# A kernel with a rebuilt opening: x in four transfers, sums of squares on TensorE, projection units ahead of the memory units

**Profile.** One profiled execution on the slowest core, in us unless ns is written; L12 is line 12 of the kernel. 1 busy time (PEld: TensorE's weight loads), 2 busy tenths in 40 slices (PEclk: granted clock), 3 DMA queues, 4 the chain that ended last, 5 costly groups with the idle time before them and its releaser, 6 DMA issues.

```text
span 2270.4 us, 32867 instructions
## 1 busy us (share of the span) xinstructions
PE 2129.6 (94%) x11670; PEld 1714.6 (76%) x11670; DVE 1186.0 (52%) x1862; ACT 851.5 (38%) x1516; POOL 778.0 (34%) x336
## 2 busy tenths in 40 slices
PE   3889999989899999899979999999999989999997
PEld 2768788768688888768757888888877667888886
DVE  6476977762533332289964333323677864333323
ACT  3333442433432332275543232322366643323221
POOL 2632332404244444300114444444411114444442
PEclk8989999999999999999989999999999999999999
DMA  3311211203233332211113333322200003333332
GB/s 120 102 56 42 63 38 40 64 2 120 66 101 92 101 102 98 70 56 47 56 28 93 93 101 92 129 93 87 71 20 19 28 22 92 100 92 101 102 102 75
DMA packets 43652, 168.98 MB, mean 74 GB/s; under 512 B 4848, under 2 KB 4912, under 8 KB 43056
## 3 DMA queue, kind: packets, MB, share of 16 engines
q1 hardware_dynamic: 43056, 163.59, 23.6%
q10 hardware_dynamic: 512, 4.24, 0.5%
HBM read 165.72 MB, written 2.10 MB: 74 GB/s over the span
## 4 chain that ended last, share of the span: by engine, by line
PE 79%; DVE 11%; issue 5%; ACT 4%; POOL 1%; DMA 1%; DVEq 0%; ACTq 0%; POOLq 0%; SPq 0%
PE bank L288 21%; PE bank L289 21%; PE bank L290 21%; PE bank L745 2%; PE bank L2010 2%; PE bank L1965 1%; DVE act_q L1019 1%; POOL WL L253 1%; PE bank L1507 1%; PE bank L1509 1%; PE bank L1508 1%; ACT Pr L2067 1%; PE bank L1991 1%; DVE ACC L415 1%; PE bank L314 1%
## 5 line engine op out<-in xcount | busy, mean ns | idle before, releaser
L253 POOL TENSOR_TENSOR WL<-raw,WR 128x1024 fp32r<-128x1024 f32 (+2 forms) x274 | 713.0, 2602 | 1031.1 <-ACT WR L249 1026.5
L288 PE MATMUL bank<-XR,WR 128*128 128x512 f32 x1528 | 616.6, 404 | 28.6 <-DVE XL L444 19.5
L290 PE MATMUL bank<-XR,WL 128*128 128x512 f32 x1528 | 597.4, 391 | 0.0
L289 PE MATMUL bank<-XL,WR 128*128 128x512 f32 x1528 | 597.1, 391 | 0.0
L249 ACT ACTIVATE WR<-raw 128x1024 fp32r<-128x1024 f32 (+2 forms) x230 | 256.0, 1114 | 781.3 <-PE bank L290 772.2
L288 PEld LDWEIGHTS bank<-XR,WR 128*128 128x128 f32 x1528 | 288.5, 189 | 103.8 <-issue 33.6
L288 PE MATMUL bank<-MR,WR 128*128 128x512 f32 (+1 forms) x856 | 338.2, 395 | 13.6 <-DVE ML L1678 6.1
L289 PEld LDWEIGHTS bank<-XL,WR 128*128 128x128 f32 x1528 | 288.7, 189 | 65.2 <-issue 8.3
L290 PEld LDWEIGHTS bank<-XR,WL 128*128 128x128 f32 x1528 | 288.1, 189 | 61.0
L289 PE MATMUL bank<-ML,WR 128*128 128x512 f32 (+1 forms) x856 | 333.1, 389 | 0.0
L290 PE MATMUL bank<-MR,WL 128*128 128x512 f32 (+1 forms) x856 | 333.0, 389 | 0.0
(11 more groups left out here) (303 smaller groups left out, 2451.9 us busy)
## 6 DMA issues: line engine op xcount, KB each, us to landing
raw<-w SPq DMA_DIRECT2D x224, 512.0 KB, 3.5
raw<-w SPq DMA_DIRECT2D x48, 704.0 KB, 4.1
raw<-w SPq DMA_DIRECT2D x16, 384.0 KB, 3.1
hT<-xT SPq DMA_DIRECT2D x1, 2048.0 KB, 7.8
hT<-xT ACTq DMA_DIRECT2D x1, 2048.0 KB, 8.0
out<-Y SPq DMA_DIRECT2D x8, 256.0 KB, 2.0
memT<-memT ACTq DMA_DIRECT2D x1, 1024.0 KB, 7.5
phi<-phi ACTq DMA_DIRECT2D x1, 1024.0 KB, 6.4
```

The source lines that it names most:

```text
L253: nc.gpsimd.tensor_tensor(WL[:, here], raw[:, here], WR[:, here].bitcast(F32), ALU.subtract).then_inc(weight_split, 1)
L288: nc.tensor.matmul(into, wr, xr(k0 + k), start=start, stop=False)
L289: nc.tensor.matmul(into, wr, xl(k0 + k), start=False, stop=False)
L290: mm = nc.tensor.matmul(into, wl, xr(k0 + k), start=False, stop=stop)
```

**Old kernel.**

| | before |
|---|---|
| median of 3 runs (lowest, highest) | 2270.2 us (2270.14, 2271.83) |
| the profiled execution, its span | 2272.19 us, 2270.4 us |
| TensorE matmul busy over the span | 2129.6 us (94%) |
| VectorE, ScalarE, GpSimd busy | 1186.0, 851.5, 778.0 us |
| granted TensorE clock, mean | 0.972 of full speed |

**Reference program.**

```python
def first_block(x, mem, ...):
    mem_n = rms_norm(mem, mem_norm)
    u = rms_norm(h, norm_pre_mix[layer])
    y_mix, q_mem = gdn_branch(u @ gdn_w_in[j], gdn_conv[j], gdn_a_log[j], gdn_dt_bias[j], gdn_out_norm[j])
    mem_k, mem_v = jnp.split(mem_n @ w_mem_kv[layer], 2, axis=-1)
    y_mem = memory_attention(q_mem, mem_k, mem_v)
    y = jnp.concatenate([y_mix, y_mem], axis=-1) @ w_out[layer]
...
def gdn_branch(proj, conv_w, a_log, dt_bias, out_norm):
    qkv, z, a, b, q_mem = jnp.split(proj, ...)
    qkv = jax.nn.silu(causal_dwconv(qkv, conv_w))
    q, k, v = jnp.split(qkv, [GDN_KW, 2 * GDN_KW], axis=-1)
    o = gated_delta_rule(...)   # chunkwise: decays, a triangular solve per chunk, a scan over chunks
    o = rms_norm(o, out_norm) * jax.nn.silu(split_heads(z, GDN_HEADS).astype(jnp.float32))
```

**Patch.** The six projection units of the first pair become a segment of their own ahead of the memory units. x is loaded in four transfers, the parameters behind it, the constant table behind the gate unit's weights. TensorE adds the squares of x, with a matrix of ones that VectorE sets. Gate unit and first projection unit are interleaved. The memory's norm lies between the projection units, and its keys and values behind them. Inside the pairs, VectorE's scaling of q by the decays, the triangular mask on the scores (pT) and the low part of the output move from ahead of the levels into or behind them. At the end of two segments ScalarE splits the next segment's first weights before the norm's root and not behind it.

```diff
-    ("heads", 8, 1), ("mem", 8, 8), ("gdn", 8, 36), ("out1", 6, 16), ("in1", 8, 44), ("down1", 11, 16),
+    ("heads", 8, 1), ("rows", 8, 6), ("mem", 8, 8), ("gdn", 8, 30), ("out1", 6, 16), ("in1", 8, 44), ("down1", 11, 16),
...
+        def squares_start(act, name):
+            src, w = START[name][:2]
+            for n in range(DT):
+                if name == "x" and n % (DT // X_PARTS) == 0:
+                    act.wait_ge(x_loaded[n // (DT // X_PARTS)], 16)
+                square_tile(act, name, n, n % 2, cols(src, n, w), w)
+        def highs_start(act, name, first, end):
+            _, w, _, tmp, dr, dl = START[name]
+            for n in range(first, end):
+                split_normed(act, None, name, n, dr[:, n], dl[:, n], cols(tmp, n % 2, w))
+        def x_scalar(act):
+            act.wait_ge(eps_set, 1)
+            functions(ROOT_SET)
+            squares_start(act, "x")
+            act.dma_start(memT[:, :], t["memT"]).then_inc(mem_loaded, 16)
+            root(act, "x")
+            highs_start(act, "x", 0, DT)
+        def split_vector(dve, name):
+            src, w, gain, tmp, dr, dl = START[name]
+            dve.wait_ge(norm_ready, NORM[name] + 1)
+            for n in range(DT + 1):
+                if n < DT:
+                    if n >= 2:
+                        dve.wait_ge(input_ready, INPUT[name] + n - 1)
+                    nc.vector.scalar_tensor_tensor(cols(tmp, n % 2, w), cols(src, n, w), param(gain, n), R[:, 0:w],
+                                                   ALU.mult, ALU.mult).then_inc(scaled, 1)
+                if n:
+                    split_normed(None, dve, name, n - 1, dr[:, n - 1], dl[:, n - 1], cols(tmp, (n - 1) % 2, w))
...
+        def x_vector(dve):
+            nc.vector.memset(ones_x[:, :], 1.0)
             nc.vector.memset(eps_col, EPS)
             nc.vector.memset(one_col, 1.0).then_inc(eps_set, 1)
+            dve.wait_ge(params_loaded, 16)
+            split_vector(dve, "x")
+        def mem_squares_vector(dve, order):
+            clear_sum(dve, order, "mem", MEM)
+            for n in range(DT - 1):
+                add_squares(dve, "mem", n, n % 2, MEM)
         def heads_tensor(pe):
+            pe.wait_ge(eps_set, 1)
+            for k in range(DT):
+                pe.wait_ge(squared, k + 1)
+                nc.tensor.matmul(bank[2][:, :], ones_x[:, :], SQ[:, k % 2 * SEQ:(k % 2 + 1) * SEQ], start=k == 0, stop=k == DT - 1).then_inc(summed, 1)
+            first_row = unit_chunks(pe, 0, 1)
+            for k in range(DT):
+                products(pe, SEG["heads"], 0, 0, 0, bank[0][:, :], lambda k: X_R[:, k], lambda k: X_L[:, k], True, True, ks=(k, k + 1),
+                         ready=(input_ready, INPUT["x"]))
+                if k >= DT // 2:
+                    next(first_row)
+            for _ in first_row:
+                pass
...
                         pe.wait_ge(s_["U_ready"], nth2(e, c))
-                        pe.wait_ge(s_["pT_ready"], nth2(e, c))
+                        pe.wait_ge(s_["qk_read"], nth2(e, c))
...
                 pe.wait_ge(s_["U_moved"], nth2(e, 6 * p + 6))
-                pe.wait_ge(s_["q_decayed_ready"], nth2(e, c))
...
+                    if b == 0:
+                        pe.wait_ge(s_["pT_ready"], nth2(e, c))
                     mm = nc.tensor.matmul(bank[6 + e][:, here], G("v_new", e), G("pT", e)[:, here], start=b == 0, stop=True)
...
                 V.tensor_tensor(blocks(G("v_beta", e)), blocks(bank[4 + e][:, :]), over_columns(row4(beta, 2 * p + e)), ALU.mult).then_inc(s_["v_beta_ready"], 1)
-            if p:
-                output_low_vector(dve, p)
             if not last:
                 whole(conv_steps(dve, p + 1, 0, 0))
             for e in BOTH:
                 dve.wait_ge(s_["norms_rooted"], nth2(e, 2 * p + 2))
                 V.scalar_tensor_tensor(G("act_q", e), G("act_q", e), QS, G("norm", e), ALU.mult, ALU.mult).then_inc(s_["queries_ready"], 1)
-            for e in BOTH:
-                dve.wait_ge(s_["row_decay_ready"], nth2(e, c))
-                dve.wait_ge(s_["queries_ready"], nth2(e, c))
-                V.tensor_tensor(G("q_decayed", e), G("q_decayed", e), G("act_q", e), ALU.mult).then_inc(s_["q_decayed_ready"], 1)
             if not last:
                 whole(conv_steps(dve, p + 1, 0, 1))
             for e in BOTH:
...
                 dve.wait_ge(s_["qk_done"], nth2(e, c))
-                order.link(V.tensor_tensor(G("pT", e), bank[2 + e][:, :], G("D_E", e), ALU.mult))
-                V.tensor_tensor(blocks(G("pT", e)), blocks(G("pT", e)), over_blocks(tri), ALU.mult).then_inc(s_["pT_ready"], 1)
+                V.tensor_tensor(G("pT", e), bank[2 + e][:, :], G("D_E", e), ALU.mult).then_inc(s_["qk_read"], 1)
+            for e in BOTH:
...
+                if lv == LAST - 1:
+                    for e in BOTH:
+                        dve.wait_ge(s_["row_decay_ready"], nth2(e, c))
+                        dve.wait_ge(s_["queries_ready"], nth2(e, c))
+                        V.tensor_tensor(G("q_decayed", e), G("q_decayed", e), G("act_q", e), ALU.mult).then_inc(s_["q_decayed_ready"], 1)
+            for e in BOTH:
+                V.tensor_tensor(blocks(G("pT", e)), blocks(G("pT", e)), over_blocks(tri), ALU.mult).then_inc(s_["pT_ready"], 1)
             late = iter(()) if last else conv_steps(dve, p + 1, 1, 1)
...
                 next(late, None)
+                if p and b == 1:
...
         def gdn_tensor(pe):
-            for _ in unit_chunks(pe, 0, 6):
+            for _ in unit_chunks(pe, 1, 1):
                 pass
             gates_tensor(pe)
+            total(pe, "mem", MEM)
+            for _ in unit_chunks(pe, 2, 2):
+                pass
+            gate_sums_tensor(pe)
+            for _ in unit_chunks(pe, 4, 2):
+                pass
+            mem_keys_tensor(pe)
             for e in BOTH:
                 norm_tensor(pe, 0, 0, e)
+            mem_values_tensor(pe)
...
         def gdn_scalar(act, order):
-            for kind, e in ((0, 0), (0, 1), (1, 0)):
-                take_row(act, 0, kind, e)
+            act.wait_ge(tile_taken, 1)
+            take_row(act, 0, 0, 0)
+            functions(ROOT_SET)
+            act.wait_ge(mem_loaded, 16)
+            squares_start(act, "mem")
+            root(act, "mem", MEM)
+            highs_start(act, "mem", 0, DT // 2)
+            take_row(act, 0, 0, 1)
+            highs_start(act, "mem", DT // 2, DT)
+            take_row(act, 0, 1, 0)
+            take_row(act, 0, 1, 1)
+            decays_scalar(act)
+            functions(SILU_SET)
             silu_row(act, 0, 0, 0)
             squares_scalar(act, 0, 0, 0)
-            take_row(act, 0, 1, 1)
+            take_row(act, 0, 2, 0)
             silu_row(act, 0, 0, 1)
             squares_scalar(act, 0, 0, 1)
-            take_row(act, 0, 2, 0)
             take_row(act, 0, 2, 1)
             for e in BOTH:
                 silu_row(act, 0, 1, e)
             functions(ROOT_SET)
-            decays_scalar(act)
+            mem_keys_scalar(act)
             norm_roots_scalar(act, order, 0, 0)
+            mem_values_scalar(act)
             for p in range(PAIRS):
...
         def gdn_vector(dve, order):
+            mem_squares_vector(dve, order)
+            split_vector(dve, "mem")
+            gate_columns_vector(dve)
             for row in pre:
                 order.link(nc.vector.memset(row[:, 0:8], 0.0))
             for e in BOTH:
                 order.link(nc.vector.memset(by_chunk(G("U", e))[LATE, :, EARLY], 0.0))
-            for kind in range(3):
+            for e in BOTH:
+                whole(conv_steps(dve, 0, 0, e))
+            gate_sums_vector(dve, order)
+            for kind in (1, 2):
                 for e in BOTH:
                     whole(conv_steps(dve, 0, kind, e))
-            decays_vector(dve, order)
+            dve.wait_ge(tables_loaded, 16)
+            decays_vector(dve)
...
                     n = i * 2 + j
-                    if not (isinstance(i, int) and j):
-                        split_ahead(act, seg, i, 4, 2 * j + 2, 2)
+                    at_end = isinstance(i, int) and j
+                    split_ahead(act, seg, i, 4, 2 * j + 2, 1 if at_end else 2)
                     act.wait_ge(unit_done, unit_after(seg, n))
                     src = bank[(seg.tile0 + j) % 2][:, :]
                     square_tile(act, norm, n, j, src)
+                    if at_end:
+                        split_ahead(act, seg, i, 4, 2 * j + 3)
                     nc.scalar.activation(cols(Y, n), src, ACT.Identity).then_inc(tile_taken, 1)
...
...
-            sp.dma_start(hT[:, :], t["xT"]).then_inc(x_loaded, 16)
-            sp.dma_start(table[:, :], t["table"]).then_inc(tables_loaded, 16)
-            sp.dma_start(params[:, :], t["params"]).then_inc(tables_loaded, 16)
+            for i in range(X_PARTS):
+                part = slice(i * DT * SEQ // X_PARTS, (i + 1) * DT * SEQ // X_PARTS)
```

(86 more changed lines are left out.)

**Predicted.** In the opening TensorE was taken to wait on VectorE, not to be the limit, with at most some 46 us to win. 13 - 3 + 17 - 6 + 4 = 25 us gave 2245 us, between 2226 and 2260.

**Effect.** The edit saved 1.8% of the run time.

| | before | after |
|---|---|---|
| median (lowest, highest), 4 runs each | 2270.17 us (2269.82, 2271.83) | 2231.29 us (2224.53, 2234.35) |
| ratio, 95% interval | | 0.9821 (0.9808 to 0.9833) |
| the profiled execution, its span | 2272.19 us, 2270.4 us | 2228.79 us, 2227.0 us |
| TensorE matmul busy | 2129.6 us | 2125.9 us |

The change takes 38.9 us off the median. TensorE's busy time is almost the same, so what went is, on balance, time in which it waited. The spans differ by 43.4 us; most of that lies in the opening.

The account below looks back on a forecast made before the run.

Parts of the forecast that it names:

- the weight splits at the joins: At the ends of two segments: splitting the next segment's first weights earlier was counted as nothing.
- The earlier root of x: Opening, norm of x: root to begin near 12 us instead of 25.16, 13 us earlier.
- GpSimd's splits meeting VectorE: Opening: GpSimd's split of the first weights falls into VectorE's splitting of x, 3 us taken off.
- The memory units under the convolutions: Opening, 106.44 to 135.22 us: memory units move under this stretch, but not wholly; 17 of 28.8 us won.
- a new wait on the memory's sum: Behind the second row unit: TensorE waits for the memory's sum of squares, startable only after the gates; 6 us lost.
- The waits on pT in the pairs: Inside the pairs: 8.0 us of TensorE's waits for the mask go, some returns inside the levels, 4 us won.
- The strongest way to the other side: Opening and pairs: first decay sum no earlier, scalings lengthen every pair by 2 us, 2278 us; slower given 0.04.

Follow-up runs that it names:

- the joins alone: The kernel before with only the earlier splits of the next segment's first weights at the two segment ends: 2264.33 us, ratio 0.9972.
- x alone: The kernel before with only x loaded in four transfers and its squares summed on TensorE: 2262.19 us, ratio 0.9963.

**Why the prediction's range held, and where its steps missed.**

The forecast was 2245 us, between 2226 and 2260, and the kernel took 2231.3 us. The direction and the range hold, but the sum of 25 us falls short of the 38.9 us measured: its largest term was read from a stretch in which TensorE was mostly at work, the weight splits at the joins were counted as nothing, and another term held only because two errors in it cancel. That the result still lies in the range is in part luck.

The main cause of the outcome is the new order of the opening, worth about 18 of the 38.9 us: with all else of the change in place and the old order put back, the kernel took 2250.1 us against 2231.3. In the old order VectorE did nothing from 60 to 80 us, while TensorE multiplied memory units, and later TensorE stood still for what VectorE did last. With the change both are busy from 60 to 80 us (17.84 and 19.54), and the first decay sum, TensorE's matmul that starts the decays of the first pair, comes at 106.0 and not at 126.7 us. TensorE's idle time up to there fell by 14.4 us: by 8.1 us behind the convolutions, 3.8 us at the memory's norm and 2.4 us between the memory units. Its busy time fell by 6.3 us for the same matmuls, at a granted clock of 0.92 and not 0.85.

How little there was to fill behind the convolutions shows in the trace of the kernel before. From the first convolution in its chain of waits to the first decay sum TensorE (the first of the busy times) worked 20.66 of 28.78 us:

```profile
106.44:135.22 28.78, 20.66 (x82) 14.99 (x81) 24.18 (x25) 10.41 (x18) 14.78 (x8) 0.83 0.26 83
```

Point by point:

- **The earlier root of x, 13 us less 3 us for GpSimd's splits meeting VectorE.** Measured: alone it brought 8.9 us, so the net of 10 us was about right, while both parts were off. The root came at 15.6 us and not at 12, because TensorE's sums set the pace: eight of them took 9.97 us, 1.25 us each, with ScalarE's squares at 0.64 us waiting for their buffers. The two matmuls that make up a sum started 0.85 us apart at first and 0.43 to 0.54 us apart later. And the splits hurt less than feared: the first scaling took 1.66 us, later ones 0.75. The Trainium skill, page "FP8 and Floating Point Precision", section "TensorE Precision Notes", says that a true fp32 product is four passes through the array; the trace agrees, a steady fp32 sum of 512 columns taking 0.86 us where an fp32r matmul takes 0.23.
- **The memory units under the convolutions, 17 us, less 6 us for a new wait on the memory's sum.** This is the step that failed: 11 us forecast, 17.9 to 18.8 us measured, and for other reasons. The prediction took the 28.8 us from the convolutions to the first decay sum as a stretch in which TensorE has little to do. In the trace of the kernel before, TensorE worked 20.66 us of it, on the projection units that were left, and stood idle for 8.1 us. So at most 8.1 us of waiting could be filled there, and all of it went. The wait for the memory's norm got no longer but shorter: 4.4 us, where the old order has 8.2. And the 11 us that TensorE stood idle from 40 to 60 us, from which the 6 us were estimated, hold 3.9 us in which it waited for VectorE to take the gate unit's result and not for the norm. For the clock the prediction had no term: matmuls that were spread between waits ran in part at the lower of the two levels (the stretch from 40 to 60 us stood at 0.62 with the old order and at 0.83 with the new). That is up to 6.3 of the 20.7 us by which the first decay sum comes earlier.
- **The waits on pT in the pairs, 8.0 us, of which 4 us would stay won.** Measured 5.3 us alone, from larger parts than forecast. The second and third pair each became 4.1 to 4.9 us shorter: the waits held each up by 3.2 us, and the levels behind them ran in part at the half clock, another 2.7 us in the two pairs, which the prediction had not counted. Against it the last pair, which has the fewest projection units to fill its gaps, grew by 2.7 us with this part alone, and some was lost in later stages.
- **The weight splits at the joins, counted as nothing.** That was wrong: alone they brought 6.8 us. In the kernel before, two GpSimd splits of 5.4 us together fell on VectorE's first operations behind the root, two of which took 2.83 us and not 0.7 us. Started before the root they end as VectorE begins, and TensorE's idle time ahead of the next segment falls from 9.7 us to 6.2 and 6.5 us at the two joins. The Trainium skill, page "SBUF — State Buffer", section "SBUF: two separate sides", says that VectorE operations with two SBUF inputs and GpSimd share one port pair, which one of them holds for a whole instruction while the other blocks; the trace agrees, VectorE's stretched operations of 2.83 us lasting a little longer than a split of 2.34 to 2.40 us.
- **The strongest way to the other side**, rows, norm and convolutions lining up on ScalarE and VectorE so that nothing is won, 2278 us. Half of it is seen: four convolutions stay on the path, from 57.95 to 78.2 us. But TensorE has units to multiply meanwhile, and it stands still only for some 4.5 us behind them, until a memory unit's weights are split.

What stays open: the order is a bundle (gate unit and first row unit interleaved, the memory's norm between the rows, its keys and values behind them), and its parts were not run one by one. And the 6.3 us at the better clock was read from one trace of each; another trace of the old order's opening, with x in four transfers alone, gives 4.6 us, and how much of this the order brings was not shown.

**What to carry to other kernels.**

Look in the table of stretches for slices in which an engine does nothing that another will wait for later (VectorE here, 0.00 of 20 us): reordering independent work so that both are busy was the largest gain here, 18 us for the same work. Before pricing such a stretch, add up how long the engine that is to be filled stands idle in it: here TensorE worked 20.7 of 28.8 us. Follow a wait past its end: here 6.4 us of waits ahead of chains of small matmuls brought 2.7 us of slower matmuls behind them. And look at when an engine that is off the path works: two GpSimd splits moved by a few microseconds brought 6.8 us.

**What the runs showed of the hardware that was not expected.**

In all three traced kernels with TensorE's waits of 2.0 us on pT (before, the joins alone, x alone) the levels behind them ran partly at the half clock, the second pair's for 18.9 to 19.5 us; in all three without them (the change, the moves inside the pairs alone, the change without the order) they took 16.6 to 16.7 us at full clock. Ahead of each fall TensorE had waited twice for about 2 us, with 16 small matmuls between.

The stage of attention in the second block, which no part of the change touches, took 226.5 us after and 224.1 us before in the traces: 226.5 to 227.0 us in the three traced kernels with the moves inside the pairs, 224.1 us in the three without them. And the four runs after lie 9.8 us apart (granted clock 0.975 to 0.981) where those before lie 2.0 us apart. A gain early in the kernel can so be trimmed or raised by a few microseconds in a later stage by where its clock falls; why it falls there was not tried.
